# Attention stage: branch projections as half-product pairs, branch a first

**Trace summary.** The page is one execution under the profiler, slowest core; times in us unless marked ns, Lnnn a source line. Parts: engine busy times, 40 slices in busy tenths (PEclk is TensorE's granted clock), DMA queues, the critical chain, the costliest instruction groups (busy, mean ns, idle before and its releaser), DMA issues.

```text
span 2797.6 us, 32564 instructions
## 1 busy us (share of the span) xinstructions
PE 2691.1 (96%) x12874; PEld 1835.6 (66%) x12874; DVE 1287.7 (46%) x2382; ACT 520.7 (19%) x854; POOL 171.8 (6%) x140
## 2 busy tenths in 40 slices
PE   7999999999899999999799999989999999999997
PEld 3788888887555555785343333334495877888886
DVE  4255666564456555544211111155473345654644
ACT  3122121122233333211000000031322112000001
POOL 1122221120000000241000000000000000000000
PEclk9999999999999999999899999999999999999998
DMA  9622121111121121226599999932103421323330
GB/s 337 225 60 60 52 60 47 51 30 38 31 68 46 44 63 46 91 80 240 224 409 409 409 409 409 409 103 76 30 1 87 132 68 46 90 80 87 91 91 30
DMA packets 327676, 374.62 MB, mean 134 GB/s; under 512 B 10033, under 2 KB 273030, under 8 KB 324230
## 3 DMA queue, kind: packets, MB, share of 16 engines
q1 hardware_dynamic: 327286, 371.93, 39.0%
q10 hardware_dynamic: 272, 1.05, 0.1%
HBM read 370.85 MB, written 2.10 MB: 133 GB/s over the span
## 4 chain that ended last, share of the span: by engine, by line
PE 89%; DVE 5%; DVEq 2%; ACT 1%; DMA 1%; issue 1%; SPq 0%; ACTq 0%
PE psum L1746 29%; PE psum L2048 12%; PE psum L2204 6%; PE psum L1475 4%; PE psum L1423 4%; PE psum L720 3%; PE psum L1119 2%; PE psum L1933 2%; PE psum L815 2%; PE psum L728 2%; PE psum L2738 2%; PE psum L1974 2%; PE psum L705 2%; PE psum L1309 2%; PE psum L1361 2%; PE psum L1338 2%
## 5 line engine op out<-in xcount | busy, mean ns | idle before, releaser
L1746 PE MATMUL psum<-arena 128*128 128x256 f32 x4144 | 908.4, 378 | 0.8 <-ACT arena L2836 0.5
L1746 PEld LDWEIGHTS psum<-arena 128*128 128x128 f32 x4144 | 778.1, 189 | 119.3 <-issue 9.1
L2048 PE MATMUL psum<-arena 128*64 128x512 f32 x1536 | 347.6, 597 | 3.0 <-issue 2.1
L2048 PEld LDWEIGHTS psum<-arena 128*64 128x64 f32 x1536 | 104.9, 136 | 217.5 <-issue 214.5
L1778 DVE TENSOR_TENSOR arena<-psum,arena 128x256 f32<-128x256 f32 x66 | 28.1, 425 | 313.2 <-ACT arena L1791 191.7
L2204 PE MATMUL psum<-arena 128*128 128x512 f32 (+1 forms) x448 | 170.6, 538 | 0.0
L1979 DVE SCALAR_TENSOR_TENSOR arena<-psum,arena 128x512 f32<-128x512 f32 x64 | 48.0, 751 | 246.4 <-PE psum L1974 245.8
L2204 PEld LDWEIGHTS psum<-arena 128*128 128x128 f32 x448 | 85.9, 192 | 82.4 <-issue 79.0
L1753 POOL TENSOR_TENSOR arena<-arena 128x512 f32<-128x512 f32 x34 | 49.1, 1444 | 1098.2 <-DMA arena<-in_w_in 641.0
L1475 PE MATMUL psum<-arena 128*128 128x512 f32 x256 | 116.3, 595 | 0.0
L1423 PE MATMUL psum<-arena 128*128 128x256 f32 x448 | 103.6, 382 | 0.0
(11 more groups left out here) (386 smaller groups left out, 3344.1 us busy)
## 6 DMA issues: line engine op xcount, KB each, us to landing
arena<-in_w_gate SPq DMA_DIRECT2D x64, 1024.0 KB, 18.4
arena<-in_w_up SPq DMA_DIRECT2D x64, 1024.0 KB, 16.5
arena<-in_w_down SPq DMA_DIRECT2D x64, 1024.0 KB, 18.1
arena<-in_w_in SPq DMA_DIRECT2D x120, 512.0 KB, 4.2
arena<-in_ada_w SPq DMA_DIRECT2D x24, 1024.0 KB, 7.4
arena<-in_w_up SPq DMA_DIRECT2D x32, 512.0 KB, 5.1
arena<-in_w_down SPq DMA_DIRECT2D x32, 512.0 KB, 5.0
arena<-in_w_out SPq DMA_DIRECT2D x16, 512.0 KB, 4.0
```

Of the source, the lines that this page charges most:

```text
L1746: mm = pe.matmul(psum[:, base + b, c * HALF:(c + 1) * HALF], w, v, start=(first and q == 0 and m in (0, 2, 3, 4)), stop=(last and q == KC ...
L2048: mm = pe.matmul(psum[64 * e:64 * e + 64, bank + n, :], tokens(e, 2 * q + k), w[:, k, 512 * n:512 * n + 512], start=(q == 0 and k == 0), s ...
```

**Timings so far.**

| | before |
|---|---|
| median of three executions | 2796.64 us |
| the profiled execution's own time | 2799.78 us |
| its span | 2797.6 us |
| TensorE busy in the span | 2691.1 us (96%) |
| VectorE busy in the span | 1287.7 us (46%) |
| ScalarE busy in the span | 520.7 us (19%) |
| attention stage, first scores to last filler part | 748.4 to 1150.8 us |
| one query pair, 798.7 to 849.4 us: TensorE / VectorE / ScalarE busy | 50.70 / 26.37 / 17.37 us of 50.70 |
| last query pair, 1103.0 to 1154.0 us: TensorE / VectorE / ScalarE busy | 50.86 / 31.36 / 15.56 us of 51.00 |

**Computes.**

```python
def merge(pr, o_a, o_b, o_c, w_proj_a, w_proj_b, w_proj_c, w_out):
    ga, gb, gc = (jax.nn.sigmoid(t) for t in pr[11:14])
    y = ga * (o_a @ w_proj_a) + gb * (o_b @ w_proj_b) + gc * (o_c @ w_proj_c)
    return y @ w_out

def gqa_softmax(qg, k, v):
    s = jnp.einsum('bqkgd,bskd->bkgqs', qg, k).astype(jnp.float32) * ATTN_SCALE
    p = jax.nn.softmax(s, axis=-1)
    return jnp.einsum('bkgqs,bskd->bqkgd', p.astype(v.dtype), v)
```

**Modification.** The branch projections get the form that the gate projections had: seven half-size products from weight sums and token sums, with VectorE's recombination. A pair's fillers are now two such matrices, p = 2q (gate) and p = 2q + 1 (branch); each takes two steps. All of branch a comes in pairs 0 to 3 and all of branch b in pairs 4 to 7. VectorE forms the four token sums of a branch in step 0 of pair 0 and of pair 4, and the weight sums of the next matrix at the end of every odd step. The multiplication by the gate, 1024 columns at once, moves to step 0 of the next pair; from pair 4 on an addition to `yT` follows it. The next query pair is projected whole in step 0. ScalarE copies out a half product in every even step. Units of weights rotate through five places instead of four. The copies of the probabilities stay with the two engines that had them.

```diff
-                c = 2 * (q // 2) + e
-                sources[unit_of_fill(q, e)] = w_in_at("g" + "ab"[q % 2], c)
-                sources[unit_of_fill(q, 2 + e)] = lambda i, b=q % 2, c=c: w_proj[b][c]
-        ws.phase("attn", 1, [(sources[n],) + unit_place(4 + n % 4) for n in range(len(sources))],
+                c = 2 * (q % 4) + e
+                sources[unit_of_fill(q, e)] = w_in_at("g" + "ab"[q // 4], c)
+                sources[unit_of_fill(q, 2 + e)] = lambda i, b=q // 4, c=c: w_proj[b][c]
+        def attn_place(n):
+            if n >= unit_of_fill(PAIRS_Q - 1, 0):
+                return 4 + n - unit_of_fill(PAIRS_Q - 1, 0)
+            return (3, 4, 5, 6, 7)[n % 5] if n > Q0 else (4, 5, 6, 7, 3)[n]
+        ws.phase("attn", 1, [(sources[n],) + unit_place(attn_place(n)) for n in range(len(sources))],
...
+        branch_sum = Carve(arena, CT_LO - 4096 + 1536, CT_LO).take(2 * S)
+        branch_t = [(HT[:, 0:4, 0:C], HT[:, 4:8, 0:C], last[:, 6:8, :].rearrange("p k (h n) -> p (k h) n", h=2))
+                    for last in (cT, aT)]
...
+        def form_fill_sums(eng, p):
+            for u in fill_units(p):
+                ws.arrived(eng, "attn", 0, u)
...
+            if p:
+                eng.wait_ge(sem("fill_phase"), 3 * p)
+            weight_sums(eng, *fill_weights(p), fill_sums(p), "fill_sums")
+        def halves(x):
+            return x.rearrange("p (j e) (h n) -> p e h j n", e=2, h=2)
+        def dve_branch_sums(dve, b):
+            x = halves((aT, bT)[b])
+            t1, t2, t3 = branch_t[b]
+            if b == 0:
+                dve.wait_ge(sem("values_in"), 3)
+            dve.tensor_tensor(t1, x[:, 1, 1], x[:, 0, 1], ALU.subtract)
+            dve.drain()
+            dve.tensor_tensor(x[:, 0, 1], x[:, 0, 1], x[:, 0, 0], ALU.subtract)
+            dve.drain()
+            dve.tensor_tensor(t2, x[:, 1, 1], x[:, 0, 1], ALU.subtract)
+            dve.drain()
+            dve.tensor_tensor(t3, x[:, 1, 0], t2, ALU.subtract)
+            dve.drain()
+            dve.sem_inc(sem("branch_sums"), 1)
...
+        def pe_fill(pe, p, phase):
+            if p % 2:
+                b = p // 8
+                x, t1, t2, t3 = (aT, bT)[b], *branch_t[b]
+                t0 = halves(x)[:, 0, 1]
             else:
+                x = HT[:, :, C:T]
+                t0, t1, t2, t3 = (ht_t[:, :, m, :] for m in range(4))
             if phase == 0:
...
-                    pe.wait_ge(sem("branch_out"), 2 * q - 1)
+                    pe.wait_ge(sem("fill_parts"), 4 * p - 1)
             if phase == 1:
...
-                    pe.wait_ge(sem("branch_out"), 2 * q)
+                    pe.wait_ge(sem("fill_parts"), 4 * p)
+                if p % 2:
+                    pe.wait_ge(sem("branch_sums"), p // 8 + 1)
             if phase >= 2:
-                pe.wait_ge(sem("gate_parts"), 4 * q + phase - 1)
+                pe.wait_ge(sem("fill_parts"), 4 * p + phase - 1)
...
-        def pe_branch(pe, q, e, part):
...
-            for k in range(4 * part, 4 * part + 4):
-                mm = pe.matmul(psum[:, 6 + e, :], ws.dst("attn", u)[:, k, :], x[:, k, :], start=(k == 0), stop=(k == KC - 1))
...
+        def dve_gated(dve, q):
+            o, c = fill_result(2 * q + 1), 2 * (q % 4)
+            y = yT[:, c:c + 2, :].rearrange("p e n -> p (e n)")
             dve.wait_ge(sem("gate_out"), 2 * q + 2)
-            done(dve, "attn", 0, unit_of_fill(q, 2 + e))
-            dve.tensor_tensor(m if q % 2 else yT[:, c, :], m, psum[:, 6 + e, :], ALU.mult)
-            dve.drain()
-            if q % 2:
-                dve.tensor_tensor(yT[:, c, :], yT[:, c, :], m, ALU.add)
+            dve.tensor_tensor(o, o, m_gate, ALU.mult)
+            dve.drain()
+            if q >= 4:
+                dve.tensor_tensor(y, y, o, ALU.add)
                 dve.drain()
             dve.sem_inc(sem("branch_out"), 1)
...
         def pe_filler(pe, s, part):
             q, r = s // 4, s % 4
-            if r < 2:
-                pe_gate(pe, q, 2 * r + part)
-            else:
-                pe_branch(pe, q, r - 2, part)
+            pe_fill(pe, 2 * q + r // 2, 2 * (r % 2) + part)
...
-                if t < 2 and q < PAIRS_Q - 1:
-                    pe_item_proj(pe, n, t)
+                if t == 0 and q < PAIRS_Q - 1:
+                    pe_item_proj(pe, n, None)
...
+                if t % 2 == 0:
+                    act_fill_copy(act, 2 * q + t // 2)
                 turned_copy(act, s, 0)
...
-            form_gate_sums(dve, 0)
+            form_fill_sums(dve, 0)
             for s in range(NSTEP):
                 q, t = s // 4, s % 4
-                if t == 0 and q:
-                    dve_branch(dve, q - 1, 1)
-                if t == 1:
-                    dve_gate(dve, q, 1)
-                if t == 2:
-                    dve_gate(dve, q, 3)
+                p = 2 * q + t // 2
+                if t % 2:
+                    dve_fill(dve, p, 1)
+                elif p:
+                    dve_fill(dve, p - 1, 3)
                 dve_max(dve, s, 0)
                 dve_max(dve, s, 1)
                 dve_scale(dve, s, 0)
                 dve_scale(dve, s, 1)
                 if t == 3 and q < PAIRS_Q - 1:
                     dve_item_done(dve, KEYS + 1 + q)
                 turned_copy(dve, s, 1)
-                if t == 0:
-                    dve_gate(dve, q, 0)
-                if t == 1:
-                    dve_gate(dve, q, 2)
-                if t == 3:
-                    dve_branch(dve, q, 0)
-                    if q < PAIRS_Q - 1:
-                        form_gate_sums(dve, q + 1)
+                if t == 0 and q:
+                    dve_gated(dve, q - 1)
+                if t % 2 == 0:
+                    dve_fill(dve, p, 0)
+                else:
+                    dve_fill(dve, p, 2)
+                    if p < 2 * PAIRS_Q - 1:
+                        form_fill_sums(dve, p + 1)
+                if q % 4 == 0 and t == 0:
+                    dve_branch_sums(dve, q // 4)
```

More of the change, by code:

```diff
@@ L209, in await_once @@
             eng.wait_ge(sem(group), n)
-        COLS = 53000
+        COLS = 53200
         arena = ctx.enter_context(nc.sbuf_tensor("arena", [P, COLS], F32))
@@ L637, in mixed_block_kernel @@
         hq_sums = [hgp.take(3 * 4, P).rearrange("p (m k) n -> p m k n", m=3) for _ in range(2)]
-        HG_END = CT_LO + 19444
+        HG_END = CT_LO + 18952
         FWD_TILES = [0, 1, 2, 3, 4]
@@ L1055, in mixed_block_kernel @@
             for e in range(2):
-                c = 2 * (q // 2) + e
-                sources[unit_of_fill(q, e)] = w_in_at("g" + "ab"[q % 2], c)
-                sources[unit_of_fill(q, 2 + e)] = lambda i, b=q % 2, c=c: w_proj[b][c]
-        ws.phase("attn", 1, [(sources[n],) + unit_place(4 + n % 4) for n in range(len(sources))],
-                 [4 + n % 4 for n in range(len(sources))])
+                c = 2 * (q % 4) + e
[6 more added lines that the diff above has]
+        ws.phase("attn", 1, [(sources[n],) + unit_place(attn_place(n)) for n in range(len(sources))],
+                 [attn_place(n) for n in range(len(sources))])
         MERGE = [("g", 0), ("g", 1), ("w", 0), ("g", 2), ("w", 1), ("g", 3), ("w", 2), ("w", 3), ("o", 0), ("o", 1), ("o", 2)]
@@ L1073, in mixed_block_kernel @@
         early = [tail.take(S) for _ in range(4)]
-        at = Carve(arena, HG_END, UNIT_LO + 4096)
+        at = Carve(arena, HG_END, UNIT_LO + 3072)
         a_v = at.take(NT, 2 * P)
@@ L1077, in mixed_block_kernel @@
         a_q = [at.take(S)]
-        gate_a, gate_u = at.take(HALF), at.take(HALF)
         at = Carve(arena, EXTRA[0], HG_END)
@@ L1081, in mixed_block_kernel @@
         m_gate = at.take(2 * S)
-        late = [at.take(S) for _ in range(3)]
+        late = [at.take(S) for _ in range(2)]
         a_prob = [at.take(T) for _ in range(2)]
@@ L1085, in mixed_block_kernel @@
         a_stat = at.take(2, 4)
+        gate_a, gate_u = at.take(HALF), at.take(HALF)
+        branch_sum = Carve(arena, CT_LO - 4096 + 1536, CT_LO).take(2 * S)
+        branch_t = [(HT[:, 0:4, 0:C], HT[:, 4:8, 0:C], last[:, 6:8, :].rearrange("p k (h n) -> p (k h) n", h=2))
+                    for last in (cT, aT)]
         SCALE = 64 ** -0.5
@@ L1175, in dve_item_done @@
                 dve.wait_ge(sem("item_turn"), turns(n) + 1)
-                t = temps(n)[2]
-                dve.tensor_tensor(t, xg, cos, ALU.mult)
+                dve.tensor_tensor(xg, xg, cos, ALU.mult)
                 dve.tensor_tensor(dst, psum[:, item_bank(n), :], sin, ALU.mult)
                 dve.drain()
-                dve.tensor_tensor(dst, dst, t, ALU.add)
+                dve.tensor_tensor(dst, dst, xg, ALU.add)
                 dve.drain()
@@ L1367, in act_values, with fill_units, fill_weights, fill_sums @@
             act.activation(cT[:, q, :], psum[:, values_place(q), :], ACT.Copy).then_inc(sem("attended"), 1)
[L1369 to L1376, removed]
+        def fill_units(p):
```

(89 more changed lines are left out.)

**Outcome.** The kernel needs nearly the same time, 0.5% more.

The changed kernel takes 2809.96 us (median of five executions, 2809.01 to 2812.89), against 2796.57 us for the kernel before, timed in turn with it on the same chip. The ratio is 1.005, with a 95% interval of 1.0038 to 1.0062. The profiled execution has a span of 2811.1 us, 13.5 us more than before.

A forecast was written before the change was run, and what follows sets the result against it. It took always-busy TensorE to bound the attention stage, so only its work and new waits count: 16 us and 3 us added, against 13 us saved and 1 us existing, about 4 us slower, 2800 us, range 2789 to 2809.

The forecast's parts named there:

- The branch projections save about 13 us of TensorE time: Attention stage, TensorE: a pair's branch work falls from 14.2 to 12.5 us, about 13 us for eight pairs.
- The second steps of pairs 0 and 4 wait 4.2 and 5.5 us behind the branch sums: Second steps of pairs 0 and 4: 5.2 us of branch sums on VectorE make TensorE wait 4.2 and 5.5 us.
- From pair 5 on the gating costs 1.6 us a pair: Last three pairs: two gating operations on VectorE, 2.6 us, precede an addition TensorE needs; 1.6 us for each pair.
- The other second steps wait 0.3 us, since the half projection no longer hides the chain: Each second step: with the half projection (3.44 us) moved to the first step, TensorE's transposes wait about 0.3 us.
- The weight sums delay the third step by 0.3 us, by 1.1 us in the last pair: Third steps: weight sums of 2.9 us on VectorE delay the maximum, 0.3 us each, 1.1 us at the last pair.
- 1 us of waits exists already and can be set against the new ones: Attention stage: 1 us of waits that exist already, set with the 13 us saved against the added waits.
- The written sum: 16 us in second steps, 3 in the others, against 13 saved and 1 of existing waits: about 4 us slower.
- The strongest way to slower: Waits for branch sums and gating each a third longer, delayed VectorE queue passing lateness on: 2808 us; slower overall 0.36.

**Why the time was not the one predicted.**

The prediction was 2800 us, about 4 us more than before, with a range of 2789 to 2809. The kernel went from 2796.57 to 2809.96 us, 13.4 us more. The direction of the sum and most of its mechanisms were right; it was too small, and the time ended just above the range.

The attention stage has eight query pairs, 0 to 7, with four steps each. In a step TensorE computes scores, runs a filler part, transposes the probabilities that ScalarE and VectorE have made of the scores, and runs another filler part.

The main cause of the slowdown: TensorE loses 25 us to VectorE's lateness in this stage, nearly twice what it saves. It is idle for 16.0 us of the stage, where it was idle for 0.1 us before, and 4.4 us more are matmuls that ran at the low clock behind two of these waits; the record does not separate the rest. 20.6 us of the loss lie in the second steps of the eight query pairs. Two parts of the change make them together. It moves half of the next projection, 3.44 us of TensorE work, from the second step to the first, and it puts new work on VectorE (branch sums, gating) at the end of the first step, in front of the second step's softmax. Either taken back alone removes most of the loss: with the half projection back in the second step the kernel took 2798.28 us, with the branch sums formed before the copy of the turned probabilities 2796.78 us (before: 2797.6 us beside both). With branch sums and gating before the copy it took 2791.92 us, 0.19% faster than before. The stage itself took 402.3 us before and 413.9 us after the change, and 402.1, 401.5 and 396.6 us in the traces of these three kernels. So the half-product form can pay, and the place of VectorE's work in its queue, with nothing left to hide it, is what lost.

Point by point:

- *The branch projections save about 13 us of TensorE time.* Right: a third step without waits fell from 10.74 to 9.04 us, 1.70 us for each of eight pairs, 13.6 us.
- *The second steps of pairs 0 and 4 wait 4.2 and 5.5 us behind the branch sums.* This is the step that failed most. It priced the two waits at their own length, which was sized well, and put what TensorE's clock does behind them at nothing. The two steps cost 6.73 and 7.65 us over a step without waits. When TensorE was given other work during the waits, the clock stayed at 1.00 and they cost 4.33 and 5.68 us. The difference, 4.4 us, is the largest single error of the sum: with TensorE idle the granted clock fell from 1.00 to 0.50, and the transposes and the filler part behind the wait ran at half rate. For the kernel it is 3.3 us net, since the third steps behind the two, which had lost nothing, lost 0.55 us each once the clock stayed up.
- *From pair 5 on the gating costs 1.6 us a pair.* Right: the second steps of pairs 5 to 7 fell by 1.46 us each, to 10.17 us, once the gating stood before the copy.
- *The other second steps wait 0.3 us, since the half projection no longer hides the chain.* Nearly right: 0.43 us in pairs 1 to 3, and 0.27 us once the gating was out of the way.
- *The weight sums delay the third step by 0.3 us, by 1.1 us in the last pair.* Too small: 0.55 us in each of pairs 1 to 3, 5 and 6, and 1.7 us in the last pair, 4.5 us in all instead of 3. The row maximum of pair 3 started 1.2 us after its scores were there. In the last pair GpSimd's sums for the next stage ran beside the second scaling, which took 1.18 us instead of 0.62. The five kernels with the new form all show that (1.17 to 1.21 us); in the kernel before, GpSimd started just behind this scaling, which took 0.62 us. That one slows the other is likely, and no run tested it.
- *1 us of waits exists already and can be set against the new ones.* About right in size: in the last pair of the kernel before, the transposes of the second, third and fourth step took 1.74 or 1.75 us instead of 1.47, 0.8 us together. The losses given here are counted on top of these, so they need no such subtraction.

The written sum is also not exact: 16 and 3 us less 13 and 1 us are 5 us, and about 4 us come out only with the unrounded 13.6 us saved.

Together: 25 us lost to lateness and 0.3 us more work in fourth steps, less 13.6 us saved, is 11.7 us; the stage is 11.6 us longer in the trace. The medians differ by 13.4 us. In the profiled execution TensorE also waited 1.6 us in the stage behind, for weight sums of GpSimd whose weights landed late; in the traces of the other kernels this wait was 0 to 0.8 us. Whether it belongs to the change or to one execution is not shown, and what delayed the landing stays open. The strongest way to slower that the prediction named came near the measured time, but not by its reasoning. Its waits for sums and gating a third longer are 4.8 us, which gives about 2805 us and not the 2808 that it states. Its mechanism, lateness passed on to the next step, was not what happened: the third steps behind the two longest waits lost nothing.

The Trainium skill, in "TensorE: Matmul & The Clock Gate", section "Terms", puts the penalty of a lowered clock at the lowered time times the share taken away. In the second step of pair 0 the granted clock was 0.50 for 6.8 us (from the means of four windows), so the estimate by that rule is 3.4 us. The comparison of the two runs shows less, 2.40 us; 1.6 us of the low time fell into the wait itself, where no matmul could be slowed, and without them the estimate is 2.6 us.

**What to carry to other kernels.**

Where one engine is always busy, moving its filler work from one step to another is not neutral: find what latency that work was hiding, and look at how much slack the chain behind it has before putting anything new in front. New work for a helper engine belongs at the point of its program where it idles for the bottleneck (here before a copy that waited 4 to 10 us for its transposes), not behind that point, even if it is the same work in the same step: that alone was worth about 13 us here. A wait of several us on TensorE should be priced with the clock that it may lose: here 2.40 us on top of 4.33 in one step, and 1.97 on top of 5.68 in another.

**What the hardware showed that was not expected.**

- The length of a wait alone did not tell whether the clock falls. With the half projection put back, TensorE ran eight 512-column instructions in 3.60 us, then idled 1.53 us before the transposes of pair 4 and 0.27 us between them, and the granted clock was 0.57 on average from 975.5 to 979.3 us, between its levels of 1.00 and 0.50 (2.4 and 1.2 GHz). With added work in the same step it ran eight such instructions in 3.60 us too and idled the same 1.53 and 0.27 us, and the clock stayed at 1.00. What made the difference is not shown.
- More work made the kernel faster: with sixteen additional 512-column instructions whose result nobody reads, the time fell from 2809.96 to 2806.51 us.
- The prices of VectorE were as even as one could wish: 1.22 to 1.23 us for every operation of 1024 columns, strided views included, near the 1.25 us that had been estimated from 693 and 426 ns at 512 and 256 columns.
